# A hybrid decoder layer on eight cores: first weights cast into their slots, adaLN slices in halves, and another order of the transposes

**Profile.** One profiled execution on the slowest core, in us unless ns is written; L12 is line 12 of the kernel. 1 busy time (PEld: TensorE's weight loads), 2 busy tenths in 40 slices (PEclk: granted clock), 3 DMA queues, 4 the chain that ended last, 5 costly groups with the idle time before them and its releaser, 6 DMA issues.

```text
span 4126.7 us, 64776 instructions; the slowest of 8 cores (4111.1 to 4126.7 us)
## 1 busy us (share of the span) xinstructions
PE 3692.3 (89%) x18765; PEld 1590.8 (39%) x19126; DVE 1991.7 (48%) x4132; ACT 1941.5 (47%) x3910; POOL 29.1 (1%) x48
## 2 busy tenths in 40 slices
PE   5675798998999998998989899998999999998988
PEld 2222343343344444333344444443344444443333
DVE  1322556464365546364365646455364646445342
ACT  1222444646544454646544454645544454645631
POOL 1000000000000000000000000000000000000000
PEclk7777899999999999999999999999999999999989
DMA  9599745452355545352354445253354535344243
GB/s 186 129 178 171 141 143 144 123 152 84 113 156 153 152 134 153 119 158 82 106 155 152 150 137 166 87 172 95 103 164 141 166 123 154 103 143 120 87 133 133
DMA packets 486894, 563.50 MB, mean 137 GB/s; under 512 B 29231, under 2 KB 448383, under 8 KB 486564
## 3 DMA queue, kind: packets, MB, share of 16 engines
q1 hardware_dynamic: 458052, 533.30, 43.1%
q0 software_dynamic: 28512, 26.04, 5.5%
HBM read 548.63 MB, written 61.90 MB: 148 GB/s over the span
## 4 chain that ended last, share of the span: by engine, by line
PE 70%; DVE 10%; DMA 6%; issue 6%; ACT 5%; SPq 1%; DVEq 0%; ACTq 0%
PE ps L792 27%; PE ps L828 19%; PE ps L953 7%; PE ps L932 4%; PE ps L799 4%; DMA s_wslot<-wb_in 2%; DMA s_arena<-w_ada 2%; PE ps L941 2%; DMA s_wslot<-wb_out 2%; PE ps L818 2%; DVE s_rp L1316 2%; PE ps L752 1%; ACT s_Pt L1141 1%; DVE s_x L1322 1%; DVE s_qBz L1363 1%
## 5 line engine op out<-in xcount | busy, mean ns | idle before, releaser
L792 PE MATMUL ps<-s_hT,s_wslot 128*128 128x512 bf16 x5487 | 1293.8, 384 | 78.9 <-DMA s_wslot<-wb_in 35.3
L1141 ACT ACTIVATE s_Pt<-ps,s_nbias 128x512 bf16<-128x512 f32 (+3 forms) x1280 | 728.0, 621 | 470.7 <-PE ps L932 239.6
L828 PE MATMUL ps<-s_wslot,s_arena 128*128 128x512 bf16 x3998 | 922.5, 379 | 5.2
L792 PEld LDWEIGHTS ps<-s_hT,s_wslot 128*128 128x128 bf16 x5632 | 542.6, 99 | 708.8 <-issue 114.5
L828 PEld LDWEIGHTS ps<-s_wslot,s_arena 128*128 128x128 bf16 x4096 | 397.9, 98 | 458.7 <-issue 0.2
L1425 DVE TENSOR_TENSOR s_arena<-s_arena 128x512 bf16<-128x512 bf16 x512 | 217.6, 425 | 734.4 <-ACT s_arena L1155 733.1
L1155 ACT ACTIVATE s_arena<-ps 128x512 bf16<-128x512 f32 x512 | 304.4, 595 | 443.4 <-PE ps L792 441.2
L799 PE MATMUL ps<-s_wslot,s_hT 128*128 128x512 bf16 x1502 | 351.4, 390 | 30.4 <-DMA s_wslot<-wb_in 28.6
L953 PE MATMUL ps<-s_Pt,s_Vint 128*128 128x512 bf16 (+3 forms) x1224 | 335.1, 351 | 22.1 <-issue 9.4
L1403 DVE TENSOR_TENSOR s_Pt<-s_Pt,s_Mown 128x256 bf16<-128x256 bf16 (+1 forms) x512 | 127.9, 256 | 344.6 <-ACT s_Pt L1141 331.3
L818 PE MATMUL ps<-s_wslot,s_attnT 128*128 128x512 bf16 x996 | 239.5, 392 | 60.9 <-DMA s_wslot<-wb_out 48.8
(11 more groups left out here) (161 smaller groups left out, 3066.8 us busy)
## 6 DMA issues: line engine op xcount, KB each, us to landing
s_wslot<-wb SPq DMA_DIRECT2D x256, 1024.0 KB, 6.4
s_wslot<-wb_in SPq DMA_DIRECT2D x96, 1024.0 KB, 6.7
s_R<-x SPq DMA_DIRECT2D x128, 512.0 KB, 9.2
s_wslot<-wb_out SPq DMA_DIRECT2D x32, 1024.0 KB, 10.1
out<-s_x SPq DMA_DIRECT2D x64, 512.0 KB, 11.9
s_arena<-w_ada SPq DMA_DIRECT2D x8, 2048.0 KB, 20.1
wb<-w_ff POOLq DMA_DIRECT2D x16, 1024.0 KB, 56.8
s_x<-w_ada SPq DMA_DIRECT2D x4, 2048.0 KB, 20.0
```

What stands on the lines that cost most here:

```text
L792: mm = e.matmul(ps[k][:, :], lhsT=wv(sl)[:, kc, c0:c0 + 128], rhs=hT[w][:, kc, :], start=(kc == 0), stop=(kc == 7))
L828: mm = e.matmul(ps[k][:, :], lhsT=uT[:, fc, tt * 128:(tt + 1) * 128], rhs=wv(sl)[:, fl, :], start=(fc == 0), stop=(fc == 31), skip_group_c ...
L1141: e.activation(out=Pt[:, (2 * st + par) % NPT, lo:TB], in_=ps[k][:, lo:TB], func=AF.Exp, bias=nbias[:, h:h + 1], scale=1.0).then_inc(free[ ...
```

**Starting point.**

- time, median of 3 runs: 4124.22 us (4123.23 to 4127.82)
- profiled execution: its own time: 4128.56 us
- its span, slowest core (all cores 4111.1 to 4126.7): 4126.7 us
- TensorE matmul busy: 3692.3 us (89%)
- VectorE busy: 1991.7 us (48%)
- ScalarE busy: 1941.5 us (47%)
- TensorE busy from 50 to 100, 100 to 150, 150 to 200 us: 24.90, 32.73, 36.29 us
- TensorE busy from 250 to 300, 300 to 350, 400 to 450 us: 31.74, 26.21, 25.97 us
- DMA share from 50 to 100, 100 to 150, 150 to 200 us: 0.98, 0.63, 0.44
- DMA share from 250 to 300, 300 to 350, 400 to 450 us: 1.04, 1.02, 1.01
- TensorE busy from 450 to 700 us: 230.19 of 250 us

**Reference program.**

```python
c_act = jax.nn.silu(c)
ada = c_act @ w_ada + b_ada                    # six rows of 1024 per sequence
shift_a, scale_a, gate_a, shift_m, scale_m, gate_m = jnp.split(ada, 6, axis=-1)
h = modulate(rmsnorm(x, g_mix), shift_a, scale_a)
gq, gk, gv, gr, gg, mq, mk, mv = jnp.split(h @ w_in, IN_SPLITS, axis=-1)
log_a = log_sigmoid(gg @ w_gla_gate + b_gla_gate) / 16
o_gla = rmsnorm(gla_mixer(gq, gk, gv, log_a), g_gla_out) * silu(gr)
o_moba = moba_mixer(mq, mk, mv, rel_bias)
x = x + gate_a * (concatenate([o_gla, o_moba]) @ w_out)
h = modulate(rmsnorm(x, g_mlp), shift_m, scale_m)
x = x + gate_m * (square(relu(h @ w_ff1)) @ w_ff2)
return rmsnorm(x, g_final)
```

**Change tried.** The plan changes in four places. First, K, Q and V weights of block 0 (the first three slot loads) are cast by GpSimd's queue straight into their slots (`cast_to_slot`); SyncE's queue then writes them from the slots to the DRAM copy for later blocks (`ws`). Second, adaLN slices 4 to 11 are loaded as two halves of 256 columns into other places, and the order of the first items changes: two bias tables come first, the first norm stands behind slice 0, slices 4 to 6 are worked on in block 0's front and the rest in its first 20 ticks. Third, in later fronts the transposes of the second norm come before the qk groups. Fourth, the transposes of kC move from the end of the front to tick 1 (banks of ring G), and the GLA steps come two ticks later.

```diff
-        GLA_AT.setdefault(7 * _c + _t, []).append((_c, _k))
+        GLA_AT.setdefault(7 * _c + _t + 2, []).append((_c, _k))
...
+        self.tab(0)
+        self.tab(1)
         for j in range(5):
             if j < 4:
                 self.bank(("am", j), 4 + j % 2)
                 self.items.append(("am", j))
...
+            if j == 0:
+                for tt in range(NT):
+                    self.items.append(("st", 0, 0, tt))
+                self.items.append(("rs", 0, 0))
+                for tt in range(NT):
+                    self.items.append(("xs", 0, 0, tt))
...
+        self.items += [("aw", 4), ("ws", 0)]
...
-        self.items.append(("w", sl, use, what))
+        if self.wnext <= NW:
+            self.direct[sl] = what
+        else:
+            self.items.append(("w", sl, use, what))
...
+            if n == 0:
+                self.items += [("aw", 5), ("ws", 1), ("ws", 2)]
             self.take(("kn", n), "A")
...
+            if n == 0:
+                self.am(4)
...
+            if n == 0:
+                self.am(5)
+                self.ada(4)
+            if prev:
+                self.tp(f, 1, 0, None)
+                self.tp(f, 1, 1, None)
             s = self.wslot(("in", 0, 512))
             for i in range(4):
                 self.group("qk", n, i, s)
-            if prev:
-                self.tp(f, 1, 0, None)
-                self.tp(f, 1, 1, None)
-            for hb in range(2):
-                self.take(("kct", n, hb), "A")
-            add(("kct", n))
+            if n == 0:
+                self.am(6)
+                self.ada(5)
...
-            if n == 0 and t >= 6 and t % 6 == 0 and t // 6 + 3 < 12:
...
+            if n == 0 and t < 20 and t % 4 == 2:
+                self.am(t // 4 + 7, 4)
+            if n == 0 and t < 24 and t % 4 == 0:
+                self.ada(t // 4 + 6, 5)
...
+            if here and t == 1:
+                for hb in range(2):
+                    self.take(("kct", n, hb), "G")
+                add(("kct", n))
...
+                elif it[0] == "ws":
+                    sl = it[1]
+                    c0 = plan.direct[sl][1]
+                    e.wait_ge(direct_in[sl], 16)
+                    e.dma_start(out=wb_in_v[:, :, c0:c0 + 512], in_=wv(sl)).then_inc(cast_in[c0], 16)
...
+            def cast_to_slot(sl):
+                c0 = plan.direct[sl][1]
+                e.dma_start(out=wv(sl), in_=w_in_v[:, :, c0:c0 + 512]).then_inc(direct_in[sl], 16)
...
+            cast_to_slot(0)
             slices_in(1)
-            cast_w_in(2064, 512)
+            cast_to_slot(1)
+            cast_to_slot(2)
             slices_in(3)
-            cast_w_in(1552, 512)
-            cast_w_in(2576, 512)
             cast_w_in(1536, 16)
```

More of the change, by code:

```diff
@@ L97, in __init__ @@
         self.nfix = 0
+        self.direct = {}
         self.items += [("aw", 0), ("aw", 1)]
@@ L114, in __init__ @@
                 self.items.append(("at", j - 1))
-        for h in range(4):
-            self.tab(h)
+            if j == 1:
+                self.tab(2)
+                self.tab(3)
+        self.items += [("aw", 4), ("ws", 0)]
         for half in range(2):
@@ L154, in tab, with am, ada @@
         self.items.append(("tab", h))
+    def am(self, j, bank=None):
+        if bank is None:
+            self.take(("am", j), "A")
+        else:
+            self.bank(("am", j), bank)
+        self.items.append(("am", j))
+        if j + 2 < 12:
+            self.items.append(("aw", j + 2))
+    def ada(self, j, bank=None):
+        if bank is None:
+            self.take(("at", j), "A")
+        else:
+            self.bank(("at", j), bank)
+        self.items.append(("at", j))
     def tp(self, g, w, half, banks):
@@ L274, in ticks @@
         rest = []
-        if n == 0:
-            self.items += [("aw", 4), ("aw", 5)]
         for t in range(64):
-            if n == 0 and t >= 6 and t % 6 == 0 and t // 6 + 3 < 12:
[L279 to L287, removed]
+            if n == 0 and t < 20 and t % 4 == 2:
+                self.am(t // 4 + 7, 4)
+            if n == 0 and t < 24 and t % 4 == 0:
+                self.ada(t // 4 + 6, 5)
             for i in range(nu):
@@ L495, in build_nc @@
     x1f = x1[:].rearrange("p t d -> p (t d)")
-    wst = [w.rearrange("p (k n) -> p k n", k=8) for w in (arena[:, 0:4096], arena[:, 4096:8192], x1f, arena[:, 4096:8192])]
+    wst = [w.rearrange("p (k n) -> p k n", k=8) for w in (arena[:, 0:4096], arena[:, 4096:8192])]
+    wsh = [[w.rearrange("p (k n) -> p k n", k=8) for w in pair] for pair in
+           ((arena[:, 0:2048], R[:, 0:2, :].rearrange("p t d -> p (t d)")), (x1f[:, 0:2048], x1f[:, 2048:4096]))]
     Gtabs = [x1f[:, i * LT:(i + 1) * LT] for i in range(4)]
@@ L508, in build_nc @@
     ident_b = cb[:, 0:128]
+    w_in_v = w_in_d.ap().rearrange("(k p) n -> p k n", p=128)
     wb_in_v = wb_in.ap().rearrange("(k p) n -> p k n", p=128)
@@ L564, in build_nc @@
         w_in = [sem("weights_in%d" % i) for i in range(NW)]
+        direct_in = [sem("weights_cast_in%d" % i) for i in range(NW)]
         x_in = [sem("x_in%d" % i) for i in range(NT)]
@@ L618, in cast_sem, with weights, slice_count @@
             return cast_1[what[1]] if what[0] == "f1" else cast_2[what[1] * 4 + what[2]]
+        def weights(e, sl, use):
+            if use:
+                e.wait_ge(w_in[sl], 16 * use)
+            else:
+                e.wait_ge(direct_in[sl], 16)
+        def slice_count(j):
+            return 16 * (j // 2 + 1) if j < 4 else 32 * (j // 2)
         def gla_read(e, m):
@@ L638, in _ @@
                     if j == 4:
+                        e.wait_ge(xs_done[0], 4)
+                    if j == 5:
                         for h in range(8):
                             e.wait_ge(tw[h], 16)
-                    if j == 5:
-                        freed(e, ("qk", 0, 3))
-                    e.dma_start(out=wst[j % 2 if j < 4 else 2 + j % 2], in_=w_ada_v[:, :, j * 512:(j + 1) * 512]).then_inc(ada_in[j % 2], 16)
+                    if j < 4:
+                        e.dma_start(out=wst[j % 2], in_=w_ada_v[:, :, j * 512:(j + 1) * 512]).then_inc(ada_in[j % 2], 16)
+                    else:
+                        for hf in range(2):
+                            c0 = j * 512 + hf * 256
+                            e.dma_start(out=wsh[j % 2][hf], in_=w_ada_v[:, :, c0:c0 + 256]).then_inc(ada_in[j % 2], 16)
+                elif it[0] == "ws":
+                    sl = it[1]
+                    c0 = plan.direct[sl][1]
+                    e.wait_ge(direct_in[sl], 16)
+                    e.dma_start(out=wb_in_v[:, :, c0:c0 + 512], in_=wv(sl)).then_inc(cast_in[c0], 16)
                 elif it[0] == "tab":
@@ L656, in _ @@
                         gla_read(e, m - 1)
+                    if m == 1 and tt == 0:
+                        ready(e, ("am", 10))
                     e.dma_start(out=R[:, tt, :], in_=x_d.ap()[b, T * TB + tt * 128:T * TB + (tt + 1) * 128, :]).then_inc(x_in[tt], 16)
@@ L670, in _ @@
                         e.wait_ge(cast_sem(what), 16)
+                    if use == 1:
+                        e.wait_ge(cast_in[plan.direct[sl][1]], 16)
                     if use:
@@ L694, in cast_w_in @@
                 e.dma_start(out=wb_in.ap()[:, c0:c0 + n], in_=w_in_d.ap()[:, c0:c0 + n]).then_inc(cast_in[c0], 16)
+            def cast_to_slot(sl):
+                c0 = plan.direct[sl][1]
+                e.dma_start(out=wv(sl), in_=w_in_v[:, :, c0:c0 + 512]).then_inc(direct_in[sl], 16)
             def slices_in(j):
-                e.wait_ge(ada_in[0], 16 * (j // 2 + 1))
+                e.wait_ge(ada_in[j % 2], slice_count(j))
                 if j:
-                    e.wait_ge(ada_in[1], 16 * ((j + 1) // 2))
+                    e.wait_ge(ada_in[(j - 1) % 2], slice_count(j - 1))
+            cast_to_slot(0)
             slices_in(1)
-            cast_w_in(2064, 512)
+            cast_to_slot(1)
+            cast_to_slot(2)
             slices_in(3)
-            cast_w_in(1552, 512)
-            cast_w_in(2576, 512)
             cast_w_in(1536, 16)
@@ L713, in _ @@
             for i in range(2):
-                slices_in(5 + i)
+                slices_in(5)
                 e.dma_start(out=wb_out.ap()[:, i * 512:(i + 1) * 512], in_=w_out_d.ap()[:, i * 512:(i + 1) * 512]).then_inc(cast_out[i], 16)
             for i in range(8):
-                slices_in(min(6 + i, 11))
+                slices_in(6 + i // 2)
                 e.dma_start(out=wb_1.ap()[:, i * 512:(i + 1) * 512], in_=w_ff1_d.ap()[:, i * 512:(i + 1) * 512]).then_inc(cast_1[i], 16)
@@ L749, in _ @@
                     k = begin(e, ("am", j))
-                    e.wait_ge(ada_in[j % 2], 16 * (j // 2 + 1))
-                    for kc in range(8):
-                        mm = e.matmul(ps[k][0:4, :], lhsT=cactT[:, kc * 4:kc * 4 + 4], rhs=wst[j % 2 if j < 4 else 2 + j % 2][:, kc, :], start=(kc == 0), stop=(kc == 7))
+                    e.wait_ge(ada_in[j % 2], slice_count(j))
```

(6 more changed lines are left out.)

**Predicted.** TensorE was taken to wait for transfers at the start and for VectorE to empty banks in later fronts. 4124 - 45 (start) - 25 (fronts) = 4054 us, between 4015 and 4096.

**Effect.** Run time stayed within half a per cent, down by 0.38%.

| | before | changed |
|---|---|---|
| executions | 4123.23 to 4130.98 us (seven) | 4109.43, 4109.80, 4112.36 us |
| ratio, 95% interval | 1 | 0.9962 (0.9947 to 0.9978) |
| profiled execution: time, span | 4128.56, 4126.7 us | 4109.43, 4107.6 us |

The kernel became 0.38% faster, some 16 us (9 to 22) of 4124; the prediction was 70 us. Executions in which one die ran at a lower granted clock are in no time or ratio of this document, and from the traces of two experiments only the cores of the other die are read.

The account below looks back on a forecast made before the run.

Parts of the forecast that it names:

- K starts about 25 us sooner, Q and V without their waits.: Block 0's start: casting straight into slots, K's first, starts K about 25 us sooner and removes the Q and V waits.
- The sum for the start: Start of the kernel: K about 25 us sooner plus about 20 us of later waits, together 45 us.
- The adaLN slices fill time in which TensorE and the DMA engines have room.: Block 0's front: slices 4 to 6, moved from the ticks, fill spare time (DMA share 0.44 from 150 to 200 us).
- Of the later waits I credit half, 20 us.: Later start: waits of 9.17 us (adaLN slice) and 19.59 us (first w_out slab), half credited, DMA full from 250 us: about 20 us.
- Fronts: most of the wait does not vanish; 1.5 to 2 us a block, 25 us in all.: Later fronts: most of the transposes' wait moves to the gv eviction; qk evictions overlapping TensorE win 1.5 to 2 us a block.
- the scores find banks that VectorE has not emptied: Later blocks: scores or f1 groups find occupied banks, a deduction already inside the 1.5 to 2 us a block.
- the 24.9 us that TensorE waits for ScalarE: Later fronts: a wait row read as the first f1 group waiting on ScalarE, 24.9 us in sum.
- Strongest way to a slower end: Early casts and write-backs delay block 0's slices, and ticks stall 3 us in 15 blocks: about 4150 us; chance of slower 0.05.

**Why the prediction was wrong: room in the DMA engines was counted, the order of the queue was not.**

The direction was right, the size was not: 70 us were forecast, 16 measured (ratio 0.9962, interval 0.9947 to 0.9978), and the measured 4110 us lie above the range, which ended at 4096.

**Main cause.** The direct casts do save time: put alone into the kernel before, they took 19 us off (ratio 0.9953), and together with the reordered fronts 45 us (0.9892). The adaLN slices moved ahead gave most of it back. In the list that SyncE walks, slices 5 and 6 and two write-backs (6 MB) stand before block 0's gg weights (32 KB). TensorE works in list order, so it stood 46.1 us for these 32 KB, then 5.7 and 15.2 us for the gv and qk weights, in the very stretch that the early K, Q and V had freed. With only slices 5 to 7 put behind the weight loads, the wait for gg was 4.42 us and the kernel 35 us faster than before (0.9915) instead of 16. That is 19 us for an order of issue, and 35 us (25 to 45) is about what the direct casts (19) and the reordered fronts (15) give by themselves: in that order the moved slices cost nothing that can be seen, and gain nothing.

**"K starts about 25 us sooner, Q and V without their waits."** Held: K at 83.19 us instead of 108.89, V at 113.09 instead of 154.85. The sum for the start took only the 25 us of K from it, though V came 41.8 us sooner; the rest was lost in the wait for gg.

**"The adaLN slices fill time in which TensorE and the DMA engines have room."** This is the step that failed: it counted room in the DMA engines and put the wait of the loads behind the slices at nothing. The room was there (DMA share 0.44 from 150 to 200 us), and the slices did fill it (0.83). But in SyncE's queue the weight loads came behind them: the load of gg took 30.6 us from issue to landing, 8.6 us before the change, and TensorE's busy time in that stretch fell from 36.29 to 21.05 us. The Trainium skill, "DMA: Bandwidth & Descriptors", section "Queues, rings and completion order", says that a sequencer such as SyncE has one row of rings and that each DMA engine consumes its descriptors in ring order. The trace agrees: the load issued behind 6 MB took 30.6 us, and 12.6 us in the kernel that has only the 2 MB of write-backs right before it.

**"Of the later waits I credit half, 20 us."** The two waits that the prediction names, 9.17 us for a slice and 19.59 us for the first w_out slab, make 28.8 us, and half of that is 14.4 and not 20. Nothing of it came from where it was looked for. TensorE waits 45.1 us for slices (20.7 + 17.7 + 6.7), 39.3 before. The wait for the first w_out slab fell from 19.59 to 2.46 us, but the slab was not there sooner: its first product began at 423.28 us instead of 405.30, as block 1 arrived 39 us later (375.99 instead of 336.83). With slices 7 to 11 of the changed kernel spread over block 0's ticks, block 1 arrived at 348.48 us and the wait was 18.70 us again, for about the same time (4106.70 and 4112.89 us). What the new plan did give is later: behind the first output projection, where TensorE had waited 18.7 us for weights (5.13 + 6.16 + 7.39), it waits for none, and the stretch from the first to the second block's output projection is 21.4 us shorter. By then the casts of the later weights are over, the last one issued at 332.49 us instead of 385.45. They wait for slices, which come earlier; but the change also lets them wait for fewer slices (`slices_in(6 + i // 2)` for `slices_in(min(6 + i, 11))`, a line that the cut diff leaves out), and no run parts the two. That stretch pays back the 18.6 us by which the first output projection is late. So the start as a whole, forecast at 45 us, gave 2.8 us.

**"Fronts: most of the wait does not vanish; 1.5 to 2 us a block, 25 us in all."** The mechanism held, the term was too large: the reordered fronts, put alone into the kernel before, took 15 us off (0.9963). The transposes waited 91.1 us before (84.3 and 6.8 for the qk and gv evictions) and wait 88.0 us now (57.2 for gv, 30.8 for gr). What is won is the overlap behind: in one front the first f1 group came 2.2 us sooner, counted from the last gr and gv products, but kC's transposes and the GLA products then still have to be done in the ticks. Also as forecast, the scores find banks that VectorE has not emptied, in a front at the start of a sequence for 0.30 and 0.95 us. TensorE's timeline of the changed kernel:

```profile
1202.21 0.37 PE L993 MATMUL ps<-s_Qt,s_Kt 64*128 64x512 bf16 x1 [0.30 <-DVE s_qBz L1424]
1203.53 0.37 PE L993 MATMUL ps<-s_Qt,s_Kt 64*128 64x512 bf16 x1 [0.95 <-DVE s_arena L1429]
```

By the intervals between output projections in the changed kernel (medians of eight cores), the blocks at the start of a sequence lose 0.7 us each, the second ones win 1.7, the third 0.5, the fourth 2.4. One row was misread: the 24.9 us that TensorE waits for ScalarE was put down to the first f1 group. It is 24.9 us after the change too; it belongs to the K groups, which follow the first norm's transposes and were not moved (at 620.46 us, for one, K waited 1.72 us for ScalarE).

**"Strongest way to a slower end: the early casts delay the slices of block 0, and the ticks stall by 3 us in 15 blocks."** Half of it happened: slice 2's product began at 57.16 us instead of 42.42. K was sooner all the same. The stalls came to 9.0 us over the whole span: 2.8 and 0.9 us for scores and 5.3 us for f1 groups, which waited for VectorE's evictions of the qk groups.

**What to carry to other kernels.**

When transfers are moved into idle DMA time, write down the issuing queue's order beside the consumer's order: what the engine needs next has to be issued first, however small it is, and a free share of the DMA engines says nothing on that. Price each part of a change in the same stretch as if the others were not there, and then look for the next wait behind it; here block 1 came 27 us sooner with the late slices spread, and the weight loads of its front took nearly all of that back. A wait row names a line, and a line used by two kinds of work has to be told apart by what ran before it.

**What the runs showed of the hardware.**

A 32 KB load issued right behind 6 MB of its own queue took 30.6 us to land, and 12.6 us where 4 MB of these, adaLN slices, came after it. The issue itself is held up too: SyncE took 16.63 us to issue this one load in the changed kernel, 4.81 us with the slices behind it, and 0.61 us before the change.

A DMA share near 1 is no fixed rate: at 1.02 (100 to 150 us) the engines moved 197 GB/s, at 1.03 (300 to 350 us) 129 GB/s. What makes the difference was not tried.

A gap also costs the products behind it, and a short one cost as much as a long one: the eight gg products took 3.57 us behind the 46 us of idle time (granted clock 0.50 from 173 to 177 us, the level of 1.2 GHz), 3.57 us behind 4.42 us of idle time with the weight loads first (0.50 from 131 to 135 us), and 1.89 us at 418 us without idle time before them (1.00 from 417 to 420 us, 2.4 GHz).
